# Own tokens stored with the halo inside, and GLU blocks in three equal pieces

## The chip, the cores and the metric

The kernel runs on all eight NeuronCores of one Trainium2 chip, the same program on each. The time is the device time of the slowest core in microseconds (us). A core has TensorE (PE, matmuls), VectorE (DVE), ScalarE (ACT), GpSimd (POOL) and SyncE (SP, which here only issues transfers); every engine works off its own instructions in order, and engines wait for each other by semaphores. TensorE writes its results to PSUM, eight banks of 512 columns of float32; ScalarE and VectorE read them there.

## The reference

One decoder layer on x of shape (4, 2048, 2048), with 16 learned meta tokens put in front of every sequence:

```python
hn = rms_norm(h, pre_norm_w)
z = hn @ w_in + b_in                      # 5120 columns
x_lru, g_lru, u_conf (2 x 1024), g_conf = split(z)
xc = causal_depthwise_conv(x_lru, width 4)
y_lru = rg_lru(xc, ...) * silu(g_lru)     # gated linear recurrence over time
v = u_conf[:1024] * sigmoid(u_conf[1024:])        # the GLU
v = causal_depthwise_conv(v, width 31)
v = silu(layer_norm(v)) @ pw_w + pw_b
y_conf = v * silu(g_conf)
y = concat(y_lru, y_conf) @ w_out
h = h + rms_norm(y, post_norm_w)          # meta tokens dropped
```

## The kernel before

Two cores share a sequence: each has 1024 own tokens and runs the recurrence also over 1040 tokens before them (for the first half of a sequence these are zeros and the meta tokens). Tokens come in 17 tiles, eight own ones (`i` 0 to 5, 7, 8), the halo (`i` 6: the last 32 tokens before the own ones) and eight of the tokens before. Own tokens are taken in eight phases: token 8n + q belongs to phase q, and a tile is one phase, 128 tokens.

For each tile ScalarE sums the squares of the tokens (`squares`, L642) and takes a root (`root`, L646), VectorE scales (`scale`, L889) into `HNB`, TensorE turns it (`transposes`, L330) into banks 6 and 7, and ScalarE and VectorE each copy half of it (`copy_t`, L651 and L895) into `HNT` (own tokens, 16 x 1024 columns) or `HNTP` (the tokens before, with the halo as its columns 1008 to 1040). Banks 6 and 7 are free for the next tile when both have copied. TensorE then multiplies weights with these columns, 16 matmuls of 128 rows summed in a bank (`proj`, L339).

The stages, in TensorE's order: the GLU blocks `j` 0 to 7 (128 channels each) while tokens still arrive; then the LRU branch, eight blocks with the input columns (`xp`, `xo`), the gate columns (`gate_g`), the width-4 convolution, the gates, and in between the width-31 convolution of the GLU's results (`conv31`); then the Conformer gate columns with layer norm; the pointwise projection; the output projection.

A GLU block has two halves `h` of 512 own tokens and the halo. For each, TensorE makes the sigmoid's columns (`ub`) in one bank and the linear ones (`ua`) in the next; ScalarE takes the sigmoid into `SG` (L657, halo L664), VectorE multiplies into `V` (L902, halo L913), eight phases of 132 columns with 4 halo columns ahead of each, and sets the halo's first two columns to zero on the cores of a first half (L918). SyncE ships `V` to device memory, from where the width-31 convolution fetches it by channels (`VP`). In blocks 2 to 7 half 0 has banks 2 and 3, half 1 banks 0 and 1 and the halo banks 4 and 5 (`u_bank`, L58), and a piece waits for the piece that had its bank before (`u_before`, L51). Blocks 0, 1 and the first half of 2 are made while the own tokens arrive, phase by phase (`glu_part`). From block 2 on the transposes of the tokens before stand between the groups of matmuls (`T_AT`).

The order on each engine is written by hand; there is no scheduler. ScalarE's and VectorE's instructions of the GLU stage stand in the same lists as the squares, roots and scales of the tiles, and a function of ScalarE that has another table loads it first (ACT_TABLE_LOAD).

Of the kernel before, what the change touches and what calls it, by code (L numbers as in the profile page):

```python
# [34 lines left out]
    "v_mu v_msq v_var v_sub v_cn v_pw v_tot v_sd2 v_rs2 v_res v_xlz "  # L35
# [48 lines left out]
def chain_free(S, kind, own, j, t):  # L84

    m = CHAIN.index((kind, own, j, t)) - 3
    if m < 0:
        return {-3: (S.v_v, u_n(7, 0)), -2: (S.a_ubh, 8), -1: (S.v_tr, 17)}[m]
    k2, o2, j2, t2 = CHAIN[m]
    return {"cv": S.v_xc, "r": S.a_r, "i": S.a_i}[k2], chain_n(o2, j2, t2)  # L90


def slot_free(S, n):

    if n < 0:
        return {-3: (S.a_ub, u_n(7, 1)), -2: (S.v_v, u_n(7, 1)), -1: (S.a_ub, u_n(7, 0))}[n]
# [32 lines left out]
def win_free(S, q):  # L129

    if q < 16:
        return (S.t_ubh if q % 2 == 0 else S.t_uah), q // 2 + 1
# [5 lines left out]
def build_program():  # L138
# [39 lines left out]
    with stack:  # L178
# [3 lines left out]
        SB_BYTES = 207 * 1024  # L182
# [38 lines left out]
        HNT = place("hnt", (KT, TO), BF16)  # L221
# [85 lines left out]
        def tr_dst(i, k0):  # L307
            if i == HALO:
                return HNTP[:, k0:k0 + 8, 1008:1040], 32
            if i < 9:  # L310
                o = (i - (i > HALO)) * 128
                return HNT[:, k0:k0 + 8, o:o + 128], 128
# [7 lines left out]
        def _(e):  # L320
# [12 lines left out]

            def win_wait(q):
# [7 lines left out]
            def glu_part(kind, j, i, n=1):  # L342
# [5 lines left out]
                if i == 4 and j == 1:  # L348
# [3 lines left out]
                ins = proj(q, PSB[u_bank(j, h) + (kind == "ua")][:, o:o + 128 * n],  # L352
                           lambda k: HNT[:, k, 128 * i:128 * (i + n)])
# [3 lines left out]
            def ub(j, h):  # L357
                e.wait_ge(S.a_ub, u_n(*u_before(j, h)))
                win_wait(win_q("ub", j))
                proj(win_q("ub", j), PSB[u_bank(j, h)], lambda k: HNT[:, k, 512 * h:512 * h + 512]).then_inc(S.t_ub, 1)  # L360

            def ua(j, h):
                e.wait_ge(S.v_v, u_n(*u_before(j, h)))
                win_wait(win_q("ua", j))
                proj(win_q("ua", j), PSB[u_bank(j, h) + 1], lambda k: HNT[:, k, 512 * h:512 * h + 512]).then_inc(S.t_ua, 1)
# [76 lines left out]
            def gate_g(j, h):  # L442
                bank = slot_bank(7 * j + 3 + h)
                win_wait(win_q("g", j))
                proj(win_q("g", j), bank, lambda k: HNT[:, k, 512 * h:512 * h + 512]).then_inc(S.t_g, 1)

            def xo(j, h, k0, k1):
                g = 7 * j + 5 + h
                bank = slot_bank(g) if k0 == 0 else PSB[g % 3]
                ins = proj(win_q("x", j), bank, lambda k: HNT[:, k, 512 * h:512 * h + 512], k0, k1)  # L450
# [33 lines left out]
            def conv31(g4):  # L484
# [3 lines left out]
                if g4 == 0:  # L488
                    e.wait_ge(S.v_vh, 8)
# [78 lines left out]
            for m in range(16):  # L568
# [9 lines left out]
                proj(win_q("gc", j), PSB[GC_BANK[m % 4]], lambda k: HNT[:, k, 512 * h:512 * h + 512]).then_inc(S.t_gc, 1)  # L578
# [57 lines left out]
        def _(e):  # L636
# [11 lines left out]
            def copy_t(i):  # L648
                e.wait_ge(S.t_tr, i + 1)
                dst, n = tr_dst(i, 0)  # L650
                e.activation(out=dst, in_=PST[TB][:, :, 0:n], func=AF.Copy).then_inc(S.a_tr, 1)  # L651

            def sigmoid_b(j, h):
                e.wait_ge(S.t_ub, u_n(j, h))
                if j >= 2:
                    e.wait_ge(S.v_v, u_n(j - 2, h))
                e.activation(out=SG[j % 2][:, 32 + 512 * h:544 + 512 * h], in_=PSB[u_bank(j, h)], func=AF.Sigmoid,  # L657
                             bias=vcol("b_in", 24 + j)).then_inc(S.a_ub, 1)
# [48 lines left out]
            for j in (3, 4):  # L707
                sigmoid_b(j, 0)
                sigmoid_b(j, 1)
# [3 lines left out]
                sigmoid_h(j)  # L713
# [3 lines left out]
            sigmoid_b(5, 0)  # L717
            sigmoid_b(5, 1)
            copy_t(14)
            copy_t(15)  # L720
            sigmoid_h(5)
            sigmoid_b(6, 0)
            sigmoid_b(6, 1)
            copy_t(16)
            sigmoid_h(6)
            sigmoid_b(7, 0)
            sigmoid_b(7, 1)
            sigmoid_h(7)
# [123 lines left out]
        def _(e):  # L852
# [613 lines left out]
```

## Time and profile before

| | |
|---|---|
| timed, median of 3 | 616.18 us (615.91 to 617.25) |
| profiled execution, span of the slowest core | 615.3 us |
| spans of the eight cores | 609.6 to 615.3 us |
| TensorE busy | 575.8 us, 94% of the span |
| VectorE, ScalarE, GpSimd busy | 340.3, 295.5, 85.8 us |
| time of the chain that ended last on TensorE | 85% |

The profiled execution is not one of the three timed ones; its own time is its span of 615.3 us, from the first to the last instruction of the slowest core, 0.9 us under the median. The page shows one core, the slowest; the trace holds all eight. Times in a timeline are us from the core's first instruction. A row of a timeline merges successive instructions of one line: start, length to the last end, engine, line, operation, what is written and read, shape and count. A matmul's row of 128x512 is 16 times the same columns against 16 pieces of weights. Some matmul records are missing (a row says x47 where 48 ran). "Idle" in brackets is the time in which the engine had nothing to run before the row, and what ended it; "issue" means that nothing the profile shows ended it.

### The profile page before, as it was taken

The page shows a single profiled execution, that of the slowest core. Times are in us where ns is not written, and L with a number is a line of the kernel's source. Part 1 is how long each engine was busy: PE and PEld are TensorE (multiplying, and loading weights), DVE is VectorE, ACT ScalarE, POOL GpSimd, SP SyncE. Part 2 cuts the span into 40 slices and gives each one's busy share as a digit, 9 for nine tenths or more (in the row PEclk, how much of TensorE's full clock was granted, in tenths as well). Part 3 has the DMA queues.
Part 4 walks back from the last instruction along what each step waited for, and adds up shares of the span by engine and source line. Part 5 has one row for each costly group of instructions (what it writes and reads, how often), then busy time and mean ns, then how long its engine had stood idle before and what let it go on. Part 6 is the DMA issues. An engine that isn't in the chain of part 4 may idle for free.

```text
span 615.3 us, 10932 instructions; the slowest of 8 cores (609.6 to 615.3 us)
## 1 busy us (share of the span) xinstructions
PE 575.8 (94%) x3815; PEld 317.3 (52%) x3872; DVE 340.3 (55%) x500; ACT 295.5 (48%) x450; POOL 85.8 (14%) x129
## 2 busy tenths in 40 slices
PE   4579899999999999999999999995999999999994
PEld 1567755555455555555565555542554444444442
DVE  4256455551124586878778686849327515344443
ACT  2349475651124757575766757337983004121211
POOL 1102001000102132231314131620210000000000
PEclk9999989999999999999999999997999999999998
DMA  8998999954899454444444452599997303444542
GB/s 182 235 225 232 229 225 236 229 108 88 150 182 157 79 105 79 78 77 79 77 78 81 80 97 55 82 163 167 163 157 161 135 1 126 148 138 136 159 160 93
DMA packets 30407, 83.57 MB, mean 136 GB/s; under 512 B 11249, under 2 KB 11377, under 8 KB 26993
## 3 DMA queue, kind: packets, MB, share of 16 engines
q0 software_dynamic: 11952, 43.52, 42.2%
q1 hardware_dynamic: 18402, 39.34, 21.1%
q8 instruction: 33, 0.54, 0.4%
q14 instruction: 20, 0.16, 0.1%
HBM read 115.82 MB, written 10.55 MB: 205 GB/s over the span
## 4 chain that ended last, share of the span: by engine, by line
PE 85%; DMA 7%; DVE 3%; issue 3%; ACT 2%; DVEq 0%; SPq 0%; ACTq 0%
PE ps L339 50%; PE ps L612 18%; DMA xs<-xo 7%; PE ps L603 4%; PE ps L467 4%; PE ps L494 3%; PE ps L330 2%; PE ps L477 1%; PE ps L481 1%; DVE c L1145 1%; PE ps L551 1%; PE ps L563 1%; ACT sprime L823 0%; DVE hnb L889 0%; DVE ip L1042 0%
## 5 line engine op out<-in xcount | busy, mean ns | idle before, releaser
L339 PE MATMUL ps<-hnt,win 128*128 128x512 bf16 (+3 forms) x1455 | 263.5, 335 | 16.7 <-ACT yc L805 6.6
L339 PEld LDWEIGHTS ps<-hnt,win 128*128 128x128 bf16 x1488 | 128.7, 99 | 130.6 <-issue 21.9
L845 ACT ACTIVATE jk<-ps 128x512 bf16<-128x512 f32 x32 | 19.1, 596 | 109.1 <-PE ps L612 108.8
L339 PE MATMUL ps<-hntp,win 128*128 128x346 bf16 (+2 forms) x576 | 66.0, 266 | 1.5 <-issue 1.3
L612 PE MATMUL ps<-wout,yl 128*128 128x512 bf16 x251 | 59.6, 379 | 0.3
L612 PE MATMUL ps<-wout,yc 128*128 128x512 bf16 x250 | 59.5, 379 | 0.3
L339 PEld LDWEIGHTS ps<-hntp,win 128*128 128x128 bf16 x576 | 42.8, 97 | 22.3 <-issue 1.7
L1205 DVE TENSOR_TENSOR outt<-ps,npost 128x512 f32<-128x512 f32 x32 | 22.0, 689 | 45.5 <-ACT jk L845 45.1
L1237 POOL DMA_DIRECT2D win<-w_in_r x36 | 19.2, 535 | 191.6 <-PE ps L339 114.3
L642 ACT ACTIVATE jk<-xs 128x2048 bf16<-128x2048 f32 (+1 forms) x17 | 32.4, 1906 | 20.8 <-DMA xs<-xo 18.7
L889 DVE SCALAR_TENSOR_TENSOR hnb<-xs,vecs,npre 128x2048 bf16<-128x2048 f32 (+1 forms) x17 | 39.9, 2350 | 1.8
L612 PEld LDWEIGHTS ps<-wout,yl 128*128 128x128 bf16 x256 | 25.1, 98 | 30.2
L612 PEld LDWEIGHTS ps<-wout,yc 128*128 128x128 bf16 x256 | 25.0, 98 | 30.3
L1245 POOL CAST xcbp<-xmp 128x346 bf16<-128x346 f32 (+1 forms) x24 | 30.9, 1289 | 24.3 <-DVE xmp L1022 24.1
L902 DVE SCALAR_TENSOR_TENSOR v<-ps,vecs,sg 128x512 bf16<-128x512 f32 x16 | 11.9, 748 | 37.5 <-PE ps L339 35.7
L467 PE MATMUL ps<-xl,dg__59 128*128 128x346 bf16 (+2 forms) x153 | 30.4, 336 | 0.4
L776 ACT ACTIVATE csq<-c 128x512 f32<-128x512 f32 x16 | 10.1, 630 | 38.7 <-DVE c L1088 38.7
L741 ACT ACTIVATE rp<-ps,vecs 128x346 f32<-128x346 f32 (+1 forms) x24 | 13.2, 549 | 30.5 <-DVE vecs L1051 16.6
L603 PE MATMUL ps<-st,pw 128*128 128x512 bf16 x126 | 27.7, 379 | 0.1
L339 PE MATMUL ps<-hnt,wine 128*128 128x512 bf16 x124 | 27.4, 379 | 0.2
L330 PE MATMUL ps<-ident,hnb 128*128 128x128 bf16 (+1 forms) x272 | 19.1, 227 | 8.1 <-DVE hnb L889 7.6
L657 ACT ACTIVATE sg<-ps,vecs 128x512 f32<-128x512 f32 x16 | 10.9, 687 | 32.8 <-PE ps L339 28.8
(129 smaller groups left out, 710.4 us busy)
## 6 DMA issues: line engine op xcount, KB each, us to landing
win<-w_in_r POOLq DMA_DIRECT2D x36, 512.0 KB, 8.6
dg<-taps POOLq DMA_DIRECT2D x16, 640.0 KB, 8.0
xs<-xo SPq DMA_DIRECT2D x8, 1024.0 KB, 12.6
xs<-xp SPq DMA_DIRECT2D x8, 1024.0 KB, 16.1
wout<-w_out POOLq DMA_DIRECT2D x16, 512.0 KB, 11.6
xe<-xo SPq DMA_DIRECT2D x8, 1024.0 KB, 5.7
out<-outt SPq DMA_DIRECT2D x32, 256.0 KB, 2.4
vd<-v SPq DMA_DIRECT2D x8, 264.0 KB, 9.5
```

Of the source, the lines that this page charges most:

```text
L330: ins = e.transpose(out=PST[TB + k // 8][:, k % 8, 0:n], in_=HNB[i % 3][0:n, k * 128:(k + 1) * 128], identity=ident[0:n, 0:n])
L339: ins = e.matmul(out, lhsT=WIN[win_slot(q)][:, k, :], rhs=rhs(k), start=(k == 0), stop=(k == KT - 1))
L467: ins = e.matmul(b[:, 0:n], lhsT=dg4[:, j * 4 + k, :], rhs=XL[j % 2][:, o + k:o + k + n], start=(k == 0), stop=(k == 3))
L494: ins = e.matmul(PSB[5][:, 128 * i:128 * i + 128], lhsT=DG[g4 % 2][:, 40 * i + 8 * m:40 * i + 8 * m + 8, :].rearrange("p a b -> p (a b)"), ...
L603: ins = e.matmul(PSB[PW_BANK[m % 8]], lhsT=PW[ci][:, co * 128:(co + 1) * 128], rhs=ST[:, ci, 4 * hh:4 * hh + 4, :].rearrange("p a b -> p ( ...
L612: return e.matmul(PSB[(i % 2) * 4 + dsl], lhsT=y[:, cc % 8, i * 128:(i + 1) * 128], rhs=WOUT[cc][:, dsl * 512:(dsl + 1) * 512], start=(cc ...
L642: e.activation(out=JK[0:n, :], in_=XS[i % 4][0:n, :], func=AF.Square, accum_out=SQ[i]).then_inc(S.a_sq, 1)
L845: e.activation(out=JK2, in_=PSB[(i % 2) * 4 + dsl], func=AF.Square, accum_out=OSQ[i][:, dsl:dsl + 1]).then_inc(S.a_osq, 1)
L889: e.scalar_tensor_tensor(out=HNB[i % 3][0:n, :], in0=XS[i % 4][0:n, :], scalar=RS[i], in1=NPRE[0:n, :], op0=ALU.mult, op1=ALU.mult).then_i ...
L1205: e.tensor_tensor(out=OUTT[i % 2][:, sl], in0=PSB[(i % 2) * 4 + dsl], in1=NPOST[:, sl], op=ALU.mult).then_inc(S.v_on, 1)
L1237: e.dma_start(out=WIN[win_slot(q)], in_=win_d[WIN_COL[q]]).then_inc(d_win[win_slot(q)], 16)
L1245: e.tensor_copy(out=(XCBO if own else XCBP)[:, t0:t0 + n], in_=(XO if own else XP)[:, t0:t0 + n]).then_inc(S.p_xcb, 1)
```

## The change

`HNT` becomes 16 x 8 x 132 columns: each phase has 4 halo columns ahead of its 128, the same layout as `V`. The halo tile is copied twice, to `HNTP` as before and to `HNT`. Wherever a half of 512 own tokens is multiplied, the matmul now reads four runs of 128 columns with 4 skipped between (`own_cols`). GLU blocks 0, 1 and 2 keep their halves and halo; blocks 3 to 7 take all 1056 columns in three pieces `p` of 352, which run over the phase borders (`HNTF` is the same memory without them). Piece `p` has banks 2p and 2p + 1. ScalarE and VectorE take three pieces of 352 (`sigmoid3`, `glu3`) instead of two halves and the halo.

```diff
 def u_n(j, h):
-    return {(0, 0): 1, (1, 0): 2, (2, 0): 3, (0, 1): 4, (1, 1): 5}.get((j, h), 2 * j + h + 1)
+    return {(0, 0): 1, (1, 0): 2, (2, 0): 3, (0, 1): 4, (1, 1): 5, (2, 1): 6}[(j, h)] if j < 3 else 3 * j + h - 2
 def u_before(j, h):
     if j < 2:
         return (0, 0) if (j, h) == (1, 1) else None
+    if j == 3:
+        return (2, 1 - h)
     return (1, h) if j == 2 else (j - 1, h)
 def u_bank(j, h):
...
-    return 0 if h == 1 else 2
+    if j == 2:
+        return 0 if h == 1 else 2
+    return 2 * h
...
-        HNT = place("hnt", (KT, TO), BF16)
+        HNT = place("hnt", (KT, NQ, 132), BF16)
+        HNTF = HNT.rearrange("p k q n -> p k (q n)")
...
+            def own_cols(h):
+                return lambda k: HNT[:, k, 4 * h:4 * h + 4, 4:132]
...
+            def ub3(j, p):
+                if j == 3 and p == 2:
+                    e.wait_ge(S.a_ubh, 3)
+                    e.wait_ge(S.a_ub, u_n(1, 1))
+                else:
+                    e.wait_ge(S.a_ub, u_n(*u_before(j, p)))
+                if j == 3 and p == 0:
+                    e.wait_ge(S.a_trh, 1)
+                    e.wait_ge(S.v_trh, 1)
+                win_wait(win_q("ub", j))
+                proj(win_q("ub", j), PSB[2 * p][:, 0:352], lambda k: HNTF[:, k, 352 * p:352 * p + 352]).then_inc(S.t_ub, 1)
...
-            for j in range(2, 8):
-                if j > 2:
-                    ub(j, 0)
-                    ua(j, 0)
-                ub(j, 1)
+            ub(2, 1)
+            ua(2, 1)
+            transposes(9)
+            halo(2)
+            for j in range(3, 8):
+                ub3(j, 0)
+                ua3(j, 0)
+                ub3(j, 1)
                 if T_AT[j][0] is not None:
                     transposes(T_AT[j][0])
-                ua(j, 1)
+                ua3(j, 1)
+                ub3(j, 2)
                 if T_AT[j][1] is not None:
                     transposes(T_AT[j][1])
-                halo(j)
+                ua3(j, 2)
...
             def copy_t(i):
                 e.wait_ge(S.t_tr, i + 1)
                 dst, n = tr_dst(i, 0)
+                if i == HALO:
+                    e.activation(out=HNT[:, 0:8, :, 0:4],
+                                 in_=PST[TB][:, :, 0:32].rearrange("p k (n q) -> p k q n", q=NQ),
+                                 func=AF.Copy).then_inc(S.a_trh, 1)
                 e.activation(out=dst, in_=PST[TB][:, :, 0:n], func=AF.Copy).then_inc(S.a_tr, 1)
```

VectorE's `copy_t` has the same second copy for the other eight of the 16 row groups. The waits for `V`, for weight slots and for free banks at the start of the LRU stage are renamed to the new pieces.

TensorE's order from the end of block 2 into block 3, before (`ps` and a number is a bank, `win4`, `win5` and `wine0`, `wine1` are weights of blocks 2 and 3, `hntp` the tokens before, of which 32 columns are the halo):

```order
L339 MATMUL ps0<-hnt_61,win4_67 128x512 [waits s_a_ub,s_d_win4]
L339 MATMUL ps0<-hnt_61,win4_67 128x512 x15
L339 MATMUL ps1<-hnt_61,win5_68 128x512 [waits s_v_v,s_d_win5]
L339 MATMUL ps1<-hnt_61,win5_68 128x512 x15
L330 MATMUL ps6<-ident_44,hnb0_99 128x128 [waits s_v_hb,s_a_tr,s_v_tr]
L330 MATMUL ps6<-ident_44,hnb0_99 128x128 x7
L330 MATMUL ps7<-ident_44,hnb0_99 128x128 x8
L339 MATMUL ps4<-hntp_62,win4_67 128x32 [waits s_a_tr,s_v_tr,s_a_ubh]
L339 MATMUL ps4<-hntp_62,win4_67 128x32 x15
L339 MATMUL ps5<-hntp_62,win5_68 128x32 [waits s_v_vh]
L339 MATMUL ps5<-hntp_62,win5_68 128x32 x15
L339 MATMUL ps2<-hnt_61,wine0_69 128x512 [waits s_a_ub,s_d_wine0]
```

Block 3 begins in bank 2, which the first half of block 2 had. The same engine from the same place on, in the changed kernel:

```order
L352 MATMUL ps4<-hntp_62,win4_67 128x32 [waits s_a_tr,s_v_tr,s_a_ubh]
L352 MATMUL ps4<-hntp_62,win4_67 128x32 x15
L352 MATMUL ps5<-hntp_62,win5_68 128x32 [waits s_v_vh]
L352 MATMUL ps5<-hntp_62,win5_68 128x32 x15
L352 MATMUL ps0<-hnt_61,wine0_69 128x352 [waits s_a_ub,s_a_trh,s_v_trh,s_d_wine0]
L352 MATMUL ps0<-hnt_61,wine0_69 128x352 x15
L352 MATMUL ps1<-hnt_61,wine1_70 128x352 [waits s_v_v,s_d_wine1]
L352 MATMUL ps1<-hnt_61,wine1_70 128x352 x15
L352 MATMUL ps2<-hnt_61,wine0_69 128x352 [waits s_a_ub,s_d_wine0]
L352 MATMUL ps2<-hnt_61,wine0_69 128x352 x15
L337 MATMUL ps6<-ident_44,hnb1_100 128x128 [waits s_v_hb,s_a_tr,s_v_tr]
L337 MATMUL ps6<-ident_44,hnb1_100 128x128 x7
```

Up to the halo of block 2 nothing moved. Block 3 now begins in bank 0, the bank of block 2's second half, and its transposes come after three pieces of 352 instead of three of 512.

ScalarE's order at the same place, in the changed kernel (`jk` are the squares, `vecs` from `vecs` the roots, `sg` the sigmoids, `hntp` the copies of turned tiles):

```order
L717 ACTIVATE sg1_77<-ps4,vecs_43 128x32 [waits s_t_ubh]
L681 ACTIVATE jk_102,vecs_43<-xs2_97 128x2048 [waits s_d_x2,s_a_sq]
L685 ACTIVATE vecs_43<-vecs_43 128x1 [waits s_v_sd] x2
L681 ACTIVATE jk_102,vecs_43<-xs3_98 128x2048 [waits s_d_x3,s_a_sq]
L681 ACTIVATE jk_102,vecs_43<-xs0_95 128x2048 [waits s_d_x0,s_a_sq]
L700 ACTIVATE sg0_76<-ps0,vecs_43 128x512 [waits s_t_ub,s_v_v]
L694 ACTIVATE hntp_62<-ps6 128x8x128 [waits s_t_tr]
L717 ACTIVATE sg0_76<-ps4,vecs_43 128x32 [waits s_t_ubh,s_v_vh]
L685 ACTIVATE vecs_43<-vecs_43 128x1 [waits s_v_sd] x2
L710 ACTIVATE sg1_77<-ps0,vecs_43 128x352 [waits s_t_ub,s_v_v,s_v_vh]
L710 ACTIVATE sg1_77<-ps2,vecs_43 128x352 [waits s_t_ub,s_v_v,s_v_vh]
```

Up to the roots behind the halo's sigmoid this list is the one before; only the sigmoids of block 3 are new in form. The sigmoid that empties bank 0 (L700) stands behind three squares and two roots.

## Rows read from the trace of the kernel before

**Rows 1.** The page: granted TensorE clock in 40 slices, and the chain that ended last

```profile
PEclk9999989999999999999999999997999999999998
...
PE 85%; DMA 7%; DVE 3%; issue 3%; ACT 2%; DVEq 0%; SPq 0%; ACTq 0%
```

**Rows 2.** Cores: span and mean granted clock

```profile
core 0: 615.3 us, clock 0.988
...
core 4: 613.9 us, clock 0.985
```

**Rows 3.** Waits of TensorE, core 0, whole span: total us, times, longest

```profile
PE ps L339 <- ACT yc L805: 6.6, 1, 6.6
...
PE ps L339 <- issue: 1.3, 2, 1.1
```

**Rows 4.** Timeline of TensorE, core 0, end of block 1 to block 4

```profile
74.92 0.63 PE L339 MATMUL ps<-hntp,win 128*128 128x32 bf16 x19
...
78.33 8.54 PE L339 MATMUL ps<-hnt,win 128*128 128x512 bf16 x31
86.70 1.06 PE L330 MATMUL ps<-ident,hnb 128*128 128x128 bf16 x16
87.59 0.97 PE L339 MATMUL ps<-hntp,win 128*128 128x32 bf16 x32
88.62 10.30 PE L339 MATMUL ps<-hnt,wine 128*128 128x512 bf16 x47
...
105.03 10.31 PE L339 MATMUL ps<-hnt,wine 128*128 128x512 bf16 x47
```

**Rows 5.** Timeline of ScalarE, core 0, up to the sigmoid of block 2

```profile
84.37 1.91 ACT L642 ACTIVATE jk<-xs 128x2048 bf16<-128x2048 f32 x1
...
86.47 1.91 ACT L642 ACTIVATE jk<-xs 128x2048 bf16<-128x2048 f32 x1
...
88.49 1.28 ACT L657 ACT_TABLE_LOAD   x1
89.78 0.69 ACT L657 ACTIVATE sg<-ps,vecs 128x512 f32<-128x512 f32 x1
```

**Rows 6.** Timeline of TensorE, core 4, block 2

```profile
79.25 7.07 PE L339 MATMUL ps<-hnt,win 128*128 128x512 bf16 x32
...
87.04 0.96 PE L339 MATMUL ps<-hntp,win 128*128 128x32 bf16 x32
```

**Rows 7.** Timeline of ScalarE, core 4, sigmoid of block 2

```profile
90.91 0.69 ACT L657 ACTIVATE sg<-ps,vecs 128x512 f32<-128x512 f32 x1
```

**Rows 8.** An idle on core 4; stretches of cores 4, 4, 0 (busy; PEclk; DMA share, GB/s)

```profile
36.19 3.57 PE L339 MATMUL ps<-hnt,win 128*128 128x128 bf16 x32 [3.10 <-DVE hnt L895]
...
33.20:36.10 2.90, 0.00 (x0) 0.00 (x0) 0.91 (x3) 2.44 (x4) 0.00 (x0) 0.86 1.04 267
36.20:42.10 5.90, 5.90 (x56) 5.90 (x57) 2.26 (x1) 1.97 (x3) 0.53 (x1) 0.50 1.01 243
42.20:46.00 3.80, 3.80 (x41) 2.76 (x39) 3.31 (x4) 0.94 (x2) 0.00 (x0) 1.00 0.87 201
...
424.90:429.90 5.00, 5.00 (x12) 1.69 (x13) 5.00 (x6) 5.00 (x14) 0.00 (x0) 0.50 1.01 165
```

**Rows 9.** Timeline of TensorE, core 0, LRU stage: 16 matmuls of 346 columns

```profile
198.04 2.51 PE L339 MATMUL ps<-hntp,win 128*128 128x346 bf16 x16
200.39 0.38 PE L477 MATMUL ps<-xcbo,wga 128*128 128x512 bf16 x1
```

**Rows 10.** Timeline of core 0: the halo tile's copy, and the first width-31 convolution

```profile
62.09 0.28 DVE L895 COPY hntp<-ps 128x256 bf16<-128x256 bf16 x1
...
62.53 1.05 PE L330 MATMUL ps<-ident,hnb 128*128 128x128 bf16 x16 [0.50 <-DVE hntp L895]
...
178.70 1.29 PE L494 MATMUL ps<-vp,dg 128*128 128x128 bf16 x20
179.82 3.62 PE L339 MATMUL ps<-hnt,win 128*128 128x512 bf16 x15
```

**Rows 11.** Timeline of VectorE, core 0, block 4: copy of a turned tile

```profile
116.34 0.69 DVE L895 COPY hntp<-ps 128x1024 bf16<-128x1024 bf16 x1 [0.20 <-PE ps L330]
```

More of the change, by code:

```diff
@@ L129, in win_free @@
 def win_free(S, q):
+    if q < 6:
+        return (S.t_ubh if q % 2 == 0 else S.t_uah), q // 2 + 1
     if q < 16:
-        return (S.t_ubh if q % 2 == 0 else S.t_uah), q // 2 + 1
+        return (S.t_ub if q % 2 == 0 else S.t_ua), u_n(q // 2, 2)
     if q < 32:
@@ L332, in transposes, with half @@
                 ins.then_inc(S.t_tr, 1)
+            def half(bank):
+                return bank.rearrange("p (q n) -> p q n", q=4)
+            def own_cols(h):
+                return lambda k: HNT[:, k, 4 * h:4 * h + 4, 4:132]
             def win_wait(q):
@@ L364, in ua, with ua3 @@
                 win_wait(win_q("ua", j))
-                proj(win_q("ua", j), PSB[u_bank(j, h) + 1], lambda k: HNT[:, k, 512 * h:512 * h + 512]).then_inc(S.t_ua, 1)
+                proj(win_q("ua", j), half(PSB[u_bank(j, h) + 1]), own_cols(h)).then_inc(S.t_ua, 1)
+            def ub3(j, p):
[9 more added lines that the diff above has]
+                proj(win_q("ub", j), PSB[2 * p][:, 0:352], lambda k: HNTF[:, k, 352 * p:352 * p + 352]).then_inc(S.t_ub, 1)
+            def ua3(j, p):
+                if j == 3 and p == 2:
+                    e.wait_ge(S.v_vh, 3)
+                    e.wait_ge(S.v_v, u_n(1, 1))
+                else:
+                    e.wait_ge(S.v_v, u_n(*u_before(j, p)))
+                win_wait(win_q("ua", j))
+                proj(win_q("ua", j), PSB[2 * p + 1][:, 0:352],
+                     lambda k: HNTF[:, k, 352 * p:352 * p + 352]).then_inc(S.t_ua, 1)
             def halo(j):
@@ L444, in gate_g @@
                 win_wait(win_q("g", j))
-                proj(win_q("g", j), bank, lambda k: HNT[:, k, 512 * h:512 * h + 512]).then_inc(S.t_g, 1)
+                proj(win_q("g", j), half(bank), own_cols(h)).then_inc(S.t_g, 1)
             def xo(j, h, k0, k1):
@@ L449, in xo @@
                 bank = slot_bank(g) if k0 == 0 else PSB[g % 3]
-                ins = proj(win_q("x", j), bank, lambda k: HNT[:, k, 512 * h:512 * h + 512], k0, k1)
+                ins = proj(win_q("x", j), half(bank), own_cols(h), k0, k1)
                 if k1 == KT:
@@ L488, in conv31 @@
                 if g4 == 0:
[L489 removed]
+                    e.wait_ge(S.v_v, u_n(7, 2))
                 else:
@@ L657, in sigmoid_b, with sigmoid3 @@
                 e.activation(out=SG[j % 2][:, 32 + 512 * h:544 + 512 * h], in_=PSB[u_bank(j, h)], func=AF.Sigmoid,
+                             bias=vcol("b_in", 24 + j)).then_inc(S.a_ub, 1)
+            def sigmoid3(j, p):
+                e.wait_ge(S.t_ub, u_n(j, p))
+                if j < 5:
+                    e.wait_ge(S.v_v, u_n(j - 2, 1))
+                    e.wait_ge(S.v_vh, j - 1)
+                else:
+                    e.wait_ge(S.v_v, u_n(j - 2, p))
+                e.activation(out=SG[j % 2][:, 352 * p:352 * p + 352], in_=PSB[2 * p][:, 0:352], func=AF.Sigmoid,
                              bias=vcol("b_in", 24 + j)).then_inc(S.a_ub, 1)
@@ L1327, in ship_v @@
             def ship_v(j):
-                e.wait_ge(S.v_v, u_n(j, 1))
+                e.wait_ge(S.v_v, u_n(j, 1 if j < 3 else 2))
                 e.wait_ge(S.v_vfix, j + 1)
```

81 lines of the change are left out of this document (48 added, 33 removed).

## The prediction

> **What bounds the kernel now.** I read the page first. The chain that ended last is TensorE for 85% of the span, and from the fifth of the 40 slices on TensorE is granted full speed but for three dips [rows 1]. So a microsecond that TensorE loses between two matmuls is a microsecond of the result, unless a later stage waits for something else. Second, the spans of the cores: core 0 takes 615.3 us, core 4 613.9 [rows 2]; they do the same work, and differ by when the first tokens arrive. Third, the waits of TensorE on core 0: behind the start-up it is short of work for the 1.3 us put down to "issue" and for one wait of 6.6 us on ScalarE in the stage of the Conformer gate columns [rows 3], and for hardly anything else. Fourth, its timeline through the GLU stage, where the change sits [rows 4]: a block of 64 wide matmuls, two groups of transposes and 32 halo matmuls follows the other without a gap. Fifth, ScalarE and VectorE in the same stretch, for how late their results are where no one waits for them yet [rows 5, 6, 11]. The sum is made against this execution: its slowest core has 615.3 us, 0.9 under the median of the three timed runs (616.18). I add my difference to that median. About 0.2% (1.2 us) is what a measurement of this kernel can tell from no change.
>
> **What goes: the halo matmuls of blocks 3 to 7.** 32 of them take 0.97 us from the first start to the last end and 19 take 0.63, so one more costs 0.34 / 13 = 0.026 us, and 32 hold TensorE for 0.83 us [rows 4]. Two starts at the same place of successive blocks are 88.62 and 105.03, a period of 16.41 us. A group of transposes takes 87.59 - 86.70 = 0.89. Then 64 matmuls of 512 columns take 16.41 - 0.83 - 2 x 0.89 = 13.80 us, 0.2156 each.
>
> **What comes: 96 matmuls of 352 columns a block.** No row has 352. 16 of 346 columns take 200.39 - 198.04 = 2.35 us, 0.1469 each [rows 9]. The slope to 512 is (0.2156 - 0.1469) / 166 = 0.00041 us a column, so one of 352 takes 0.1494 and 96 take 14.34. The block goes from 14.63 to 14.34: 0.29 us less, over five blocks **-1.45 us**. All of it stands on TensorE's path. At the end of block 7 the short halo matmuls also leave the engine without queued work: the smaller of the two "issue" waits is 1.3 - 1.1 = 0.2 us, and I take it as gone: **-0.2 us**. The longer one, 1.1 us among the halo matmuls of blocks 0 and 1 on this core, is in code that stays.
>
> **The two new copies of the halo tile.** ScalarE and VectorE each copy 32 tokens a second time, into the phase layout, ahead of the copy that the next transposes wait for. On VectorE that copy starts at 62.09 and lasts 0.28, and TensorE, which is waiting, goes on at 62.53 [rows 10]. The new one has as many elements in a finer order; I take **+0.3 us** for it, between nothing and twice that.
>
> **The new wait, in front of block 3.** This is the term that decides. Before, block 3 began in bank 2, whose sigmoid ran long ago (block 2, first half). Now its first piece goes to bank 0, which the second half of block 2 has only just filled, and the matmul waits for that half's sigmoid. On ScalarE this sigmoid stands behind two squares of 1.91 us and a table load of 1.28: it starts at 89.78 and ends at 90.47 [rows 5]. TensorE is through with the halo of block 2 at 87.59 + 0.83 = 88.42 [rows 4]. So on core 0 it would stand **2.05 us**. On core 4 it is through at 87.04 + 0.83 = 87.87, and the sigmoid starts at 90.91 and, at the same 0.69, ends at 91.60 [rows 6, 7]: **3.73 us**. Core 0 has less only because its block 2 ran slowly: its 32 wide matmuls took 8.54 us [rows 4] where core 4's took 7.07 [rows 6]. Behind the waiting matmul stands everything that TensorE still has to do, and no other engine runs short of something to give it meanwhile. The second matmul group of block 3 needs the GLU of block 2, one instruction of VectorE behind the sigmoid, while the first group itself takes 2.4 us: hidden. Pieces 1 and 2 wait for bank 2 and for the halo in bank 4, long done.
>
> **The clock behind the wait.** Such an idle has a price of its own in this trace. On core 4 TensorE idled 3.10 us until 36.19, and from 36.20 to 42.10 it was granted 0.50, the lower of its two levels (1.2 GHz instead of 2.4); then 1.00 [rows 8]. Half of 5.9 us is 2.95 lost. On core 0, behind the long wait of the gate stage, 424.90 to 429.90 was at 0.50: 2.5 lost [rows 8]. The smallest such loss is the 8.54 - 7.07 = 1.5 us of core 0 in block 2, after 1.1 us of idle among short matmuls. The lower end is nothing, if the clock holds. The idle to come (2 to 3.7 us) is nearest to the first row, so I take **+2.7 us**.
>
> **What moves and costs nothing.** The transposes come earlier in a block: after three pieces and after five, 7.2 and 12.8 us behind its start, where they came at 10.3 and 14.7. The tightest is the second group of block 4: 16.12 us of block 3 and 12.84 more, 28.96 behind the start of block 3, at 119.4 or later if that starts at 90.5. It needs VectorE's copy of the group before, which runs from 116.34 to 117.03 [rows 11] behind the normalising of two token tiles. If it stays there, the cover is 2.4 us, and would be only 0.3 without the new wait. Sigmoids and GLUs are three short instructions a block where there were two long ones and a short one, on engines that wait for TensorE here. Window loads are freed by the last piece instead of the halo, at nearly the same place in the block.
>
> **The strided reads.** 832 matmuls of 512 columns (64 in block 2, 256 for each of the LRU gate, the LRU input and the Conformer gate) now read four runs of 128 with 4 columns skipped between them. No row shows that. From below it is nothing; from above it is four separate matmuls of 128. Twenty of these in the width-31 convolution, whose reads start 0 to 4 columns into rows of 132, take 179.82 - 178.70 = 1.12 us, 0.056 each [rows 10]. Four cost 0.224, 0.0084 more than one of 512: at most 7.0 us in all. I take nothing, by the convolution: its starts are off in the same way, and 0.056 is what the slope gives for 128 columns (0.2156 - 384 x 0.00041 = 0.057). The Trainium skill speaks against the change here ("SBUF — State Buffer", section "Specifications (TRN2)"): memory lines have 16 bytes, and "each cross to a new line pays a penalty". A run of 128 columns that starts 8 bytes into such a line touches 17 lines where it touched 16. By that rule each wide matmul would pay for four more lines; the convolution's rows show no such pay, and by them the term is nothing.
>
> **The sum.** Core 4: 613.9 + 3.73 + 2.7 + 0.3 - 1.45 - 0.2 = 619.0. Core 0: 615.3 + 2.05 + 2.7 + 0.3 - 1.65 = 618.7. The slowest core goes from 615.3 to 619.0, +3.7, so the median goes to **619.9 us**.
>
> **Rivals.**
> *The wait comes, the clock holds.* Core 4 then ends at 616.3 and core 0 at 616.0, +1.0: 617.2. For it: over the 2.9 us of core 4's idle the granted clock was still 0.86 in the mean [rows 8], so it fell only late, and an idle of 2 us may end before that. Against it: it did fall there, and on core 0 after 1.1 us of idle among short matmuls. 10%.
> *The wait does not bite, and the kernel is faster.* Core 0: 615.3 + 0.3 - 1.65 = 613.95, -1.35: 614.8. It needs ScalarE to reach the sigmoid of block 2 some 2 us sooner on core 0 and 3.7 on core 4, at the latest when TensorE ends the halo. Nothing in the change touches what stands ahead of it on ScalarE. 6%.
> *The strided reads cost.* At a quarter of the bound, 0.002 us each, 832 add 1.7 us to the forecast: 621.6. With the wait absent this alone would make the kernel slower from 1.6 us on. The line rule above would be its mechanism. 6%.
>
> **How the numbers follow.** The forecast with wait and clock has 78%; its own range is 618.4 to 620.5, with the clock term between 1.5 and 2.95 and the copies between 0 and 0.6. The range reaches down towards the second case and up to the third: 616.9 to 621.8. Faster than 614.95: the 6% of the second rival. Within: 8%, most of the first rival, whose 617.2 lies just inside the bound of 617.4. Slower: 86%.
>
> **What would show it.** In the changed profile: a wait of TensorE on a sigmoid in front of block 3, about 2 us on a core whose block 2 was slow and 3.7 on the others; a granted clock of 0.50 for some 3 to 6 us behind it; a block period of 16.1 us from block 4 on; matmuls of 512 columns 0.2156 us apart as before. I am wrong if TensorE goes into block 3 without a gap, if it does but at full clock, or if wide matmuls in the LRU stage are further apart.

## The result and the profile after

The changed kernel takes 619.63 us (median of five executions, 619.07 to 620.15), the kernel before in the same series 617.25. Its ratio to the kernel before is 1.0054, with a 95% interval of 1.004 to 1.0068: slower by 2.5 to 4.2 us. Ratios are taken over undisturbed executions, so they are not quite quotients of medians. The prediction was 619.9.

The profiled execution has a span of 618.1 us on its slowest core. First the page's row of the granted clock and its chain, which answer to [rows 1]:

```profile
PEclk9998999999999999999999999996999999999998
...
PE 85%; DMA 7%; issue 3%; DVE 2%; ACT 2%; DVEq 0%; SPq 0%; ACTq 0%
```

TensorE is still 85% of the chain; the page's slices of 15.4 us are too coarse to show the fall of the clock that is met below. Next the spans of the cores, which answer to [rows 2]:

```profile
core 0: 613.1 us, clock 0.984
core 1: 617.6 us, clock 0.986
...
core 5: 618.0 us, clock 0.985
core 6: 618.1 us, clock 0.983
```

Other cores are last than before. Which core comes last is decided ahead of block 3: the three last ones (1, 5 and 6) start the halo of block 2 at 86.31 to 86.78 us, the other five at 82.36 to 83.38, and this order differs from one execution to the next. So the comparison has to be made from a fixed place of the program, the end of the halo of block 2. Waits of TensorE on core 6, answering to [rows 3]; columns are total us, times, longest:

```profile
PE ps L352 <- ACT yc L858: 6.6, 1, 6.6
...
PE ps L352 <- ACT sg L700: 4.1, 1, 4.1
...
PE ps L337 <- DVE hntp L951: 0.6, 1, 0.6
PE ps L352 <- issue: 0.2, 1, 0.2
```

The wait of the gate stage is the old one. The second row is new, on the tile SG that the sigmoids write. The timeline of TensorE on the same core shows its place, and answers to [rows 4, 6]; columns are start, length, engine, line, operation, and in brackets the idle before it:

```profile
78.98 7.07 PE L352 MATMUL ps<-hnt,win 128*128 128x512 bf16 x32
...
86.78 0.96 PE L352 MATMUL ps<-hntp,win 128*128 128x32 bf16 x32
91.80 8.93 PE L352 MATMUL ps<-hnt,wine 128*128 128x352 bf16 x48 [4.06 <-ACT sg L700]
...
107.13 9.71 PE L352 MATMUL ps<-hnt,wine 128*128 128x352 bf16 x64
...
123.23 2.55 PE L352 MATMUL ps<-hnt,wine 128*128 128x352 bf16 x16
```

Four things are to be read here. The 32 strided matmuls of block 2 take 7.07 us, as the unstrided ones did. Block 3 begins after an idle of 4.06 us. Its first 48 matmuls take 8.93 us, where 48 at full clock take 7.32 (a row of the filled wait below). And from there a block has a period of 123.23 - 107.13 = 16.10 us, where it had 16.41.

ScalarE on core 6, the same stretch, answering to [rows 5, 7]:

```profile
85.24 1.91 ACT L681 ACTIVATE jk<-xs 128x2048 bf16<-128x2048 f32 x1
...
87.33 1.91 ACT L681 ACTIVATE jk<-xs 128x2048 bf16<-128x2048 f32 x1
...
89.36 1.28 ACT L700 ACT_TABLE_LOAD   x1
90.65 0.69 ACT L700 ACTIVATE sg<-ps,vecs 128x512 f32<-128x512 f32 x1
```

The sigmoid ends at 90.65 + 0.69 = 91.34; TensorE starts 0.46 us later, and 0.46 to 0.47 on all eight cores. Busy time and granted clock of core 6 in three stretches, answering to [rows 8]; columns are the stretch, its length, busy time of PE, PEld, DVE, ACT and POOL, granted clock, DMA share and GB/s:

```profile
88.10:91.60 3.50, 0.00 (x0) 0.00 (x0) 0.31 (x2) 3.47 (x5) 0.00 (x0) 1.00 0.99 189
91.70:95.10 3.40, 3.30 (x12) 1.76 (x13) 2.44 (x6) 2.31 (x5) 0.00 (x0) 0.50 0.98 222
95.20:98.50 3.30, 3.30 (x24) 2.17 (x23) 3.19 (x3) 1.84 (x2) 0.00 (x0) 1.00 1.00 247
```

While TensorE stands on this core, the clock is still granted in full. It is at 0.50, the lower of its two levels (1.2 GHz), about when TensorE begins again, and back at 1.00 some 3.4 us later. On core 5 the low stretch begins 0.9 us ahead of the block and is twice as long; its timeline's row of the block's start, and then that stretch with the columns as above:

```profile
91.58 10.21 PE L352 MATMUL ps<-hnt,wine 128*128 128x352 bf16 x48 [4.30 <-ACT sg L700]
```

```profile
90.70:97.40 6.70, 5.82 (x20) 2.93 (x21) 5.12 (x8) 3.86 (x7) 0.00 (x0) 0.50 1.00 234
```

On all eight cores the idle is 4.06 to 4.30 us, and the clock falls on all eight: four show the short stretch (1, 2, 6, 7), four the long one (0, 3, 4, 5). From the end of the halo of block 2, counted 0.82 us behind the first start of its row, to the first matmul of the LRU stage it is 83.46 to 85.20 us, 84.24 in the mean, where it was 79.78 on every core before. This stretch is the GLU stage of the experiments below.

### The profile page after: what moved, and what is told of

Its sections match the earlier page's. It is cut to its first block, busy times and chain, and to the rows that moved or that the text cites. A ratio compares the mean times of both kernels' runs of the same rounds, so it can differ in the third digit from the quotient of the medians.

```text
span 618.1 us, 10980 instructions; the slowest of 8 cores (613.1 to 618.1 us)
## 1 busy us (share of the span) xinstructions
PE 579.1 (94%) x3851; PEld 331.1 (54%) x3872; DVE 340.6 (55%) x501; ACT 295.6 (48%) x451; POOL 85.7 (14%) x129
## 4 chain that ended last, share of the span: by engine, by line
PE 85%; DMA 7%; issue 3%; DVE 2%; ACT 2%; DVEq 0%; SPq 0%; ACTq 0%
PE ps L352 50%; PE ps L651 18%; DMA xs<-xo 7%; PE ps L506 4%; PE ps L642 4%; PE ps L533 3%; PE ps L337 2%; PE ps L520 1%; PE ps L516 1%; DVE hnb L942 1%; DVE c L1214 1%; PE ps L590 1%; PE ps L602 1%; ACT sprime L876 0%; PE ps L543 0%
## 5 line engine op out<-in xcount | busy, mean ns | idle before, releaser
L352 PE MATMUL ps<-hnt,win 128*128 128x512 bf16 (+3 forms) x1584 | 270.2, 328 | 15.6 <-ACT yc L858 6.6
L352 PEld LDWEIGHTS ps<-hnt,win 128*128 128x128 bf16 x1584 | 139.2, 100 | 123.8 <-issue 20.8
L352 PE MATMUL ps<-hntp,win 128*128 128x346 bf16 (+2 forms) x480 | 63.1, 284 | 0.4 <-issue 0.2
L352 PEld LDWEIGHTS ps<-hntp,win 128*128 128x128 bf16 x480 | 40.1, 97 | 20.7 <-issue 0.5
L352 PE MATMUL ps<-hnt,wine 128*128 128x352 bf16 x192 | 31.1, 324 | 4.1 <-ACT sg L700 4.1
L969 DVE SCALAR_TENSOR_TENSOR v<-ps,vecs,sg 128x352 bf16<-128x352 f32 x15 | 8.7, 583 | 33.4 <-PE ps L352 33.4
L352 PEld LDWEIGHTS ps<-hnt,wine 128*128 128x128 bf16 x192 | 19.1, 101 | 14.5 <-issue 4.1
```

The lines of the kernel that those rows point to most:

```text
L352: ins = e.matmul(out, lhsT=WIN[win_slot(q)][:, k, :], rhs=rhs(k), start=(k == 0), stop=(k == KT - 1))
```

## The experiments

My theory after the result: four terms make the difference. The wait for the sigmoid in bank 0 costs TensorE 4.3 us, the clock behind it 2.0 in the mean, the second halo copy 0.3, and the 352-column pieces give back nearly 2. The layout costs nothing. The rivals: it is the strided layout that makes the time, or the pieces do, or the wait has another cause than that sigmoid. Each kernel was timed against the kernel before on its own chip.

| kernel | us, median | ratio to before, 95% interval |
|---|---|---|
| the change | 619.63 | 1.0054 [1.004, 1.0068] |
| other banks | 612.98 | 0.9972 [0.9958, 0.9986] |
| layout alone | 616.12 | 1.002 [1.0003, 1.0037] |
| wait filled with matmuls | 616.75 | 1.003 [1.0018, 1.0042] |
| sigmoid ahead of the squares | 616.67 | 1.0032 [1.002, 1.0044] |
| other banks, halo copy on GpSimd | 613.19 | 0.9962 [0.9947, 0.9976] |
| the same, and one place of VectorE's order | 613.12 | 0.9964 [0.9948, 0.9979] |
| other banks, one place of VectorE's order | 613.21 | 0.9966 [0.995, 0.9982] |
| other banks, both places of VectorE's order | 612.32 | 0.9949 [0.993, 0.9968] |
| before, with two more copies | 614.18 | 0.999 [0.9973, 1.0006] |

**Other banks.** The pieces of block 3 to 7 go to banks 2, 0 and 4 instead of 0, 2 and 4, so that the first piece meets the bank whose sigmoid ran long ago. (The special case of block 3 and the end conditions of the chains follow; all uses of 2 * p become the function.)

```diff
 def u_bank(j, h):
     if j == 2:
         return 0 if h == 1 else 2
-    return 2 * h
+    return (2, 0, 4)[h]
```

> The changed kernel with the banks of the three pieces turned: piece 0 in banks 2 and 3, piece 1 in 0 and 1, piece 2 in 4 and 5. Block 3 then begins in the bank that the first half of block 2 left long ago, and the piece that needs bank 0 comes 4.8 us later, when the sigmoid of block 2's second half (4.2 us behind the halo in the changed kernel, release included) has just ended. My theory (the loss is the wait for that sigmoid and the clock that falls in it): no wait over 0.5 us in front of block 3, no granted clock of 0.50 there, 77.8 to 78.3 us from the end of block 2's halo to the first LRU matmul on every core (79.8 before, 83.5 to 85.2 in the changed kernel), and a time of 613.5 to 615.0 us. Rival 1 (the pieces or the strided reads themselves cost): the wait is gone but the stage stays over 79.8 us and the time at or above 616. Rival 2 (the wait only moves to piece 1): an idle of 1 us or more 4.8 us behind the halo, a time of 616 to 618.

Measured: 0.9972, so this kernel is faster than the kernel before and than the change. TensorE goes from the halo into block 3 without idle on every core, the wait does not move on to the second piece either, and the clock holds there. The first bank is thus the cause of the loss, with ScalarE's list as it stands; layout, pieces and list are the same here and do not cost that time. (That another list would take the same wait away is shown further down, where the sigmoid moves.) On six cores the GLU stage takes 78.0 to 78.7 us; core 6 has 80.0 and core 4 82.2. TensorE, VectorE and ScalarE of core 4 show why, around block 5:

```profile
133.05 1.05 PE L335 MATMUL ps<-ident,hnb 128*128 128x128 bf16 x16 [2.25 <-DVE hntp L949]
...
126.93 2.35 DVE L940 SCALAR_TENSOR_TENSOR hnb<-xs,vecs,npre 128x2048 bf16<-128x2048 f32 x1
...
129.46 2.35 DVE L940 SCALAR_TENSOR_TENSOR hnb<-xs,vecs,npre 128x2048 bf16<-128x2048 f32 x1
131.73 0.58 DVE L967 SCALAR_TENSOR_TENSOR v<-ps,vecs,sg 128x352 bf16<-128x352 f32 x1
132.22 0.68 DVE L949 COPY hntp<-ps 128x1024 bf16<-128x1024 bf16 x1
...
123.05 1.91 ACT L679 ACTIVATE jk<-xs 128x2048 bf16<-128x2048 f32 x1 [5.90 <-DMA xs<-xp]
```

The squares of token tile 16 waited 5.90 us for its tokens; VectorE's two normalisings of 2.35 us followed, and the copy that the second transposes of block 5 wait for stood behind both. The 2.25 us of idle were followed by a fall of the clock there. The prediction gave the same group of block 4 a cover of 0.3 us once the new wait is gone; here, on a core whose tokens are late, the group of block 5 has none.

**Layout alone.** The kernel before with rows of 132 columns a phase and strided reads of 4 x 128, without the second copy of the halo and without the pieces of 352.

```diff
-        HNT = place("hnt", (KT, TO), BF16)
+        HNT = place("hnt", (KT, NQ, 132), BF16)
...
-                proj(win_q("g", j), bank, lambda k: HNT[:, k, 512 * h:512 * h + 512]).then_inc(S.t_g, 1)
+                proj(win_q("g", j), half(bank), own_cols(h)).then_inc(S.t_g, 1)
```

> The kernel before with nothing but the layout: own tokens in rows of 132 columns, so that all matmuls of 512 own columns read four runs of 128 with 4 columns between; halves and halo in the GLU blocks as before, no second copy of the halo. My theory (strided reads are free): wide matmuls 0.2158 us apart, 79.8 us for the GLU blocks 3 to 7, a time within 0.2% of the kernel before, about 616.2. Rival (each run pays for its line borders): up to 0.008 us more for each of about 1150 wide matmuls, a time between 617.5 and 625. What the run also tells: whether the third LRU block keeps its 28.99 us, which is 28.36 in the changed kernel.

Measured: 1.002, with an interval that just leaves 1 out. Inside the trace nothing answers to it: the GLU stage is 79.78 us on all cores and the LRU blocks have 25.76, 28.36, 29.00 and 28.36, as before. No stage shows a cost of the strides. Where the 0.2% lies, if it is there, is not shown: what stands ahead of block 3 varies by some us between cores and executions.

**The wait filled.** The changed kernel with 20 matmuls of 512 columns, whose result nobody reads, into bank 2 ahead of block 3. They fill the time in which TensorE would idle.

```diff
             halo(2)
+            e.wait_ge(S.a_ub, u_n(2, 0))
+            win_wait(win_q("ub", 3))
+            for k in range(20):
+                e.matmul(PSB[2], lhsT=WIN[win_slot(win_q("ub", 3))][:, k % KT, :], rhs=own_cols(0)(k % KT), start=True, stop=True)
             for j in range(3, 8):
```

> The changed kernel with 20 matmuls of 512 columns, whose results nobody reads, in front of block 3, in bank 2: TensorE works through the wait instead of idling. My theory (the wait and the clock each have their own price): block 3 starts as late as in the changed kernel, 4.2 to 4.6 us behind the halo of block 2, but at full clock, so blocks 3 to 7 take 77.8 us on every core instead of 79.2 to 80.8, and the time falls by 1.4 to 3 us against the changed kernel, to about 617.5. Rival (the fall of the clock costs nothing, the wait is all): the time stays at 619.6. Rival 2 (the clock falls for another reason than idling): granted clock of 0.50 behind the filler too, 619.6 or more.

Measured: 1.003, against 1.0054 for the change; the two intervals still touch, so it is the trace that decides. TensorE on core 6:

```profile
85.30 0.96 PE L352 MATMUL ps<-hntp,win 128*128 128x32 bf16 x32
86.11 4.48 PE L457 MATMUL ps<-hnt,wine 128*128 128x512 bf16 x20
90.43 7.32 PE L352 MATMUL ps<-hnt,wine 128*128 128x352 bf16 x48
```

The filler occupies 90.43 - 86.11 = 4.32 us, the time of the wait, and the 48 matmuls behind it take 7.32 instead of the 8.62 to 10.22 of the eight cores behind the idle. The clock stays at 1.00 through the GLU stage on all cores. The stage is 82.17 to 82.32 us, against 84.24 in the mean with the idle: the fall of the clock costs 2.0 us in the mean (1.3 to 2.9 by the 48 matmuls), the wait the rest, and useless work in this wait is cheaper than idling in it.

**The sigmoid first.** The changed kernel with the sigmoid of block 2's second half ahead of the two squares on ScalarE; the banks stay.

```diff
+            sigmoid_b(2, 1)
             squares(11)
             squares(12)
...
-            sigmoid_b(2, 1)
```

> The changed kernel with one change in ScalarE's list: the sigmoid of block 2's second half stands ahead of the squares of tiles 11 and 12 instead of behind them. Banks as in the changed kernel. My theory (the place of that sigmoid on ScalarE sets the wait): it ends about 4 us sooner, the wait in front of block 3 falls from 4.2 us to under 1, the clock does not fall, and the time comes to 613.8 to 615.5, like that of the kernel with the banks turned. The two squares and the roots of tiles 11 and 12 come 2 us later; the transposes that need them (second of block 3, first of block 4) have more than that in hand. Rival (the wait is for something else than that sigmoid, for instance the second halo copy or the weights): the wait and the 619.6 stay.

Measured: 1.0032. By the ratios that is some 1.4 us under the change where 4 to 6 were expected, so most of the gain did not come. Core 2, TensorE and then VectorE:

```profile
82.32 2.55 PE L352 MATMUL ps<-hnt,wine 128*128 128x352 bf16 x16 [0.27 <-issue]
87.12 6.61 PE L352 MATMUL ps<-hnt,wine 128*128 128x352 bf16 x32 [2.25 <-DVE v L958]
...
85.94 0.15 DVE L932 TENSOR_SCALAR vecs<-vecs 128x1 f32<-128x1 f32 x1 [1.94 <-ACT jk L681]
86.11 0.75 DVE L958 SCALAR_TENSOR_TENSOR v<-ps,vecs,sg 128x512 bf16<-128x512 f32 x1
```

The wait for the sigmoid is gone, and its successor stands one group of matmuls further on: the second group goes to the next bank of the same pair, which VectorE's GLU has to empty, and the GLU stands in VectorE's list behind an instruction that waits for the second square. I had moved one list and not looked at the other. The idle of 2.25 us is there on all eight cores, and the clock fell behind it on two only. So two edits take the wait for the sigmoid away, another first bank and another place in ScalarE's list, but only the first leaves none in block 3.

**The halo copy on GpSimd.** Other banks, with the second halo copy made by GpSimd from the plain halo tile.

```diff
-                if i == HALO:
-                    e.activation(out=HNT[:, 0:8, :, 0:4],
-                                 in_=PST[TB][:, :, 0:32].rearrange("p k (n q) -> p k q n", q=NQ),
-                                 func=AF.Copy).then_inc(S.a_trh, 1)
...
-                if i == HALO:
-                    e.tensor_copy(out=HNT[:, 8:16, :, 0:4],
-                                  in_=PST[TB + 1][:, :, 0:32].rearrange("p k (n q) -> p k q n", q=NQ)).then_inc(S.v_trh, 1)
...
+            for k0 in (0, 8):
+                e.tensor_copy(out=HNT[:, k0:k0 + 8, :, 0:4],
+                              in_=HNTP[:, k0:k0 + 8, 1008:1040].rearrange("p k (n q) -> p k q n", q=NQ)).then_inc(S.a_trh, 1)
```

> The other banks, with the second halo copy taken off ScalarE and VectorE and made by GpSimd out of the plain halo tile, which nobody waits for until block 3. My theory of the copies (+0.3 us): the transposes behind the halo tile wait 0.50 for VectorE again instead of 0.63 to 0.81, and the kernel is 0.3 us under the other banks alone, 612.7. Theory of the third LRU block: its 28.99 us before and 28.36 after hang on the number of instructions ahead of it on ScalarE and VectorE, one more each in the changed kernel. This kernel has the old number again, so by it the third block is 28.99 here and the 0.3 us are lost again, 613.3. Rival: they hang on the GLU in three pieces, and the block stays at 28.36.

Measured: 0.9962; against the other banks alone (0.9972) the intervals overlap. The trace decides on the term. TensorE on core 1, and GpSimd's copies:

```profile
62.43 1.05 PE L335 MATMUL ps<-ident,hnb 128*128 128x128 bf16 x16 [0.50 <-DVE hntp L941]
...
62.42 3.29 POOL L1330 COPY hnt<-hntp 128x256 bf16<-128x256 bf16 x2 [3.03 <-DVE hntp L941]
```

The wait is 0.4 to 0.5 us on all cores again, as in [rows 10]; in the changed kernel it was 0.6 to 0.8 on seven of them. GpSimd's 3.29 us stand beside work that no one waits for. The third LRU block is a surprise: 28.71 us, neither of the two values expected. It is taken up in the last section.

**VectorE's order at one place**, and the same beside the halo copy on GpSimd. The normalising of token tile 16 goes behind the copy of tile 14.

```diff
                 scale(i)
-                scale(i + 1)
+                if j == 3:
+                    scale(i + 1)
             glu3(5, 0)
             copy_t(14)
+            scale(16)
             glu3(5, 1)
```

> The other banks with VectorE's new order alone: the normalising of token tile 16 stands behind the copy of tile 14. My theory (the cover of the second group of transposes of block 5 was eaten by normalising that waits for late tokens): the wait of 1.7 to 2.3 us in the transposes of tile 15 is gone on the cores where the tokens come late, the GLU stage is 77.9 to 78.5 on all eight, and the slowest core loses 1 to 3 us less there: 612.2. Rival: the copy of tile 14 waits for the late tile 15 as well, whose normalising still stands ahead of it, and half of the wait stays: 612.8.

> Both edits, the halo copy on GpSimd and VectorE's new order (normalising of token tile 16 behind the copy of tile 14). All cores: no wait in front of block 3, none of the transposes of tile 15, a GLU stage of 77.9 to 78.4, no clock dip in it: 612.0, by 0.3 to 1.0 under the other banks alone, if the third LRU block keeps 28.36; 612.6 if it is 28.99.

Measured: 0.9966 alone, 0.9964 with the copy on GpSimd; no gain over the other banks that the intervals could show. Alone, the GLU stage is 77.9 to 78.6 on all eight cores. With the GpSimd copy seven have 77.9 to 78.3, but core 2 has 80.6. The wait stood there in the second transposes of block 4, the very ones that the prediction had named as the tightest, where this edit changed nothing. TensorE, VectorE and ScalarE of core 2:

```profile
114.76 1.05 PE L335 MATMUL ps<-ident,hnb 128*128 128x128 bf16 x16 [2.33 <-DVE hntp L941]
...
108.64 2.35 DVE L935 SCALAR_TENSOR_TENSOR hnb<-xs,vecs,npre 128x2048 bf16<-128x2048 f32 x1
...
111.17 2.35 DVE L935 SCALAR_TENSOR_TENSOR hnb<-xs,vecs,npre 128x2048 bf16<-128x2048 f32 x1
113.44 0.58 DVE L959 SCALAR_TENSOR_TENSOR v<-ps,vecs,sg 128x352 bf16<-128x352 f32 x1
113.93 0.68 DVE L941 COPY hntp<-ps 128x1024 bf16<-128x1024 bf16 x1
...
104.75 1.91 ACT L678 ACTIVATE jk<-xs 128x2048 bf16<-128x2048 f32 x1 [3.84 <-DMA xs<-xp]
```

The pattern is that of block 5: late tokens, two normalisings in a row, and the copy behind both.

**VectorE's order at both places.** Other banks, with the same split at both.

```diff
                 copy_t(10 + 2 * (j - 3))
+                if j == 4:
+                    scale(14)
                 glu3(j, 1)
...
                 scale(i)
-                if j == 3:
-                    scale(i + 1)
             glu3(5, 0)
```

> The other banks, with VectorE's new order at both places: the normalising of token tile 14 behind the copy of tile 12, and that of tile 16 behind the copy of tile 14. My theory: with the earlier place mended too, the 2.3 us that the transposes of tile 13 stood on one core where tile 14 came late (the run with the copy on GpSimd and one place mended) are gone, and the GLU stage is 77.8 to 78.6 on all eight cores whenever the tokens come. The time is 612 to 613: the late cores have no GLU wait left, but start-up sets which core is last. Rival: with the normalising moved, a later wait takes the place (tile 14's own transposes, in block 5), of 0.5 us or more on late cores.

Measured: 0.9949, the lowest ratio of all; the whole kernel is 2.0 to 4.3 us faster than the kernel before. The GLU stage takes 77.88 to 78.10 us on all eight cores, without a wait in it. The latest core, 5: TensorE, and VectorE's normalising, copy, normalising:

```profile
116.83 1.06 PE L335 MATMUL ps<-ident,hnb 128*128 128x128 bf16 x16
...
110.39 2.35 DVE L940 SCALAR_TENSOR_TENSOR hnb<-xs,vecs,npre 128x2048 bf16<-128x2048 f32 x1
...
113.16 0.68 DVE L949 COPY hntp<-ps 128x1024 bf16<-128x1024 bf16 x1
...
114.01 2.35 DVE L940 SCALAR_TENSOR_TENSOR hnb<-xs,vecs,npre 128x2048 bf16<-128x2048 f32 x1
```

The copy is done 3.0 us ahead of the transposes. That it beats the other banks alone is shown for the waits, not for the time: the intervals of the two overlap.

**The kernel before with two more copies.** One more instruction on ScalarE and one on VectorE: a copy of the halo tile into memory that nobody reads.

```diff
+                if i == HALO:
+                    e.activation(out=DUP[:, 0:8, :], in_=PST[TB][:, :, 0:26], func=AF.Copy)
                 e.activation(out=dst, in_=PST[TB][:, :, 0:n], func=AF.Copy).then_inc(S.a_tr, 1)
...
+                if i == HALO:
+                    e.tensor_copy(out=DUP[:, 8:16, :], in_=PST[TB + 1][:, :, 0:26])
                 e.tensor_copy(out=dst, in_=PST[TB + 1][:, :, 0:n]).then_inc(S.v_tr, 1)
```

> The kernel before with one more instruction on ScalarE and one on VectorE: a second copy of the halo tile (26 of its 32 tokens) into memory that no one reads. By my price of the copies the transposes behind it wait 0.3 us longer. If the third LRU block's 28.99 us hang on the number of instructions ahead of it, it is 28.36 here and the kernel gains 0.3 net, 615.9 against 616.2; if they hang on the GLU in three pieces, it stays at 28.99 and the kernel loses 0.3.

Measured: 0.999, no difference that the interval can tell. The trace tells more: the transposes behind the halo tile wait 0.6 to 0.7 us instead of 0.4 to 0.5, and the third LRU block has 28.36 us instead of 28.99 on all eight cores. So the 0.63 us that the changed kernel gained there do not come from its GLU or its layout; one more instruction ahead on each of two engines has the same effect.

## Why the prediction came out

The time was 619.63 where 619.9 was predicted, but the sum holds by errors that cancel.

- **The wait in front of block 3** came at its place, with its releaser, on every core, and the other banks show that it is the cause. Its size was short: the rows' idle is 4.06 to 4.30 us, and counted as the sum counts it, from 0.83 us behind the first start of the halo's row, 4.2 to 4.4, where the sum had 3.73 for core 4. The step that failed is "through at 87.87, and the sigmoid ends at 91.60": it let TensorE start when the sigmoid ends, and TensorE starts 0.46 us behind that end; 3.73 and 0.46 are the 4.2 of core 4, and four other cores have 0.24 more because TensorE was through sooner there. The Trainium skill ("Perfetto Trace Analysis", section "DVE / Act Engine Instruction (TENSOR_ADD, Activation, etc)") says that the profiler's end of an instruction comes before its semaphore update has reached the other engines; the trace agrees, with an end at 91.34 and a start at 91.80 on core 6. The 2.05 us of core 0 did not occur: they hung on a block 2 run at the low clock, and no core had that in this execution.
- **The clock** fell on all cores, as forecast against the first rival. Its price was 2.0 us in the mean, where the sum had 2.7. The step that failed is the choice of the nearest row: the idle of 3.10 us in [rows 8] was followed by a low stretch of 5.9 us. Four of the eight cores lost 2.2 to 2.9 us, much as that row had it; the other four had a low stretch of only some 3.4 us, after an idle longer than that one, and lost 1.3 to 1.7.
- **The pieces of 352 columns.** Their spacing was 0.1494 us by the slope, and a block period of 16.12 was expected; 16.10 to 16.11 was measured. With the gap of 0.2 at the stage's end the sum had -1.65; in the kernel with VectorE's order at both places, where nothing waits, the GLU stage is 77.88 to 78.10 against 79.78: -1.7 to -1.9.
- **The second halo copy**: +0.3 was predicted. The wait behind it was 0.4 to 0.5 us before and 0.6 to 0.8 behind the change, on seven cores each, so 0.2 to 0.3 more, and it is 0.4 to 0.5 again with the copy on GpSimd.
- **The strided reads**: nothing was predicted, and nothing is seen: 7.07 us for 32 of them in block 2, and the same LRU blocks with the layout alone. The rule of the Trainium skill on lines of 16 bytes ("SBUF — State Buffer", section "Specifications (TRN2)") does not show in these matmuls: in four runs of 128 they take what they took in one of 512.
- **The transposes**: the prediction gave the second group of block 4 a cover of 2.4 us with the wait and 0.3 without. With the wait filled or idle no core lost anything there; without it, late cores lost 2.33 us at this group (the halo copy on GpSimd and one place of VectorE's order) and 2.25 at the same group of the next block (other banks). What it missed is that the cover depends on when a core's tokens arrive; it was read on one core of one execution.
- **The LRU stage** was left at its old time, and it took 0.63 us less. No step of the prediction had looked there.

The books from the end of block 2's halo to the LRU stage: +4.3 for the wait, +2.0 for the clock and -1.9 for the pieces is +4.4; measured is 84.24 - 79.78 = +4.46. With +0.3 for the copy and -0.63 in the LRU stage it is +4.1 us for the kernel, near the upper end of the 2.5 to 4.2 that the ratio gives. The prediction had +3.7: its wait was too small, its clock too dear, and the LRU's gain was missing. That it came within 0.3 us of the time was luck; that the time grew, and by what, was not.

## What to carry to other kernels

When the order of buffers is changed, look at the first buffer of the new order and at who releases it last in the old one: the same three banks in another order made the difference between 3.3 us lost and 1.7 gained. A wait on the bounding engine is paid more than once: the release that comes after the other engine's end, then the clock behind it; if it cannot be avoided, work in it that nobody needs was cheaper here than an idle. And a move ahead in one engine's list is worth only as much as the next list allows: the sigmoid put first handed the wait to VectorE, and the removed wait laid bare a copy that stood behind two normalisings.

## What the runs showed of the hardware that I had not expected

**An engine's list has places where it stands still for a quarter to half a microsecond, and they move with the number of instructions.** In the kernel before, in the third LRU block, two rows of core 0, ScalarE and VectorE:

```profile
237.93 0.63 ACT L776 ACTIVATE csq<-c 128x512 f32<-128x512 f32 x1 [0.72 <-DVE c L1088]
...
242.91 1.06 DVE L1022 TENSOR_SCALAR xmp<-ps,vecs 128x348 f32<-128x348 f32 x2 [0.46 <-DVE ip L1037]
```

The same two places in the kernel before with two more copies:

```profile
231.65 0.63 ACT L779 ACTIVATE csq<-c 128x512 f32<-128x512 f32 x1 [0.44 <-DVE c L1093]
...
236.28 1.07 DVE L1027 TENSOR_SCALAR xmp<-ps,vecs 128x348 f32<-128x348 f32 x2
```

And with the halo copy on GpSimd:

```profile
229.32 0.63 ACT L822 ACTIVATE csq<-c 128x512 f32<-128x512 f32 x1 [0.44 <-DVE c L1147]
...
234.30 1.07 DVE L1081 TENSOR_SCALAR xmp<-ps,vecs 128x348 f32<-128x348 f32 x2 [0.46 <-DVE ip L1096]
```

ScalarE's idle is 0.28 us longer in the kernel before, and VectorE's 0.46 us come between two instructions of its own, with no other engine as the releaser. With both the block takes 28.99 us, with VectorE's alone 28.71, with neither 28.36. The kernel with the GpSimd copy has exactly as many instructions ahead on VectorE as the kernel before, and VectorE's pause is there; on ScalarE it has six more (waits of the pieces' sigmoids), and ScalarE's is gone. So the place in the list decides, shown by adding one instruction and by taking one away. What happens at such a place is not shown. The Trainium skill ("Advanced Engine Details and Errata", section "ISA Cache") says that an engine's instruction cache has only two lines of 256 instructions; a pause while the next line is fetched would fit, but that is a guess, as no run here shows where a line ends.

**The same idle had two prices.** Late in an idle of 4.06 to 4.30 us and behind it the granted clock was low for some 3.4 us on four cores and some 6.8 on the other four. The loss is about half of the part in which TensorE works: on core 5 it worked 5.82 us of the long stretch, and its 48 matmuls took 10.21 - 7.32 = 2.89 us longer; on core 6 it worked 3.30 us of the short one, and they took 1.61 longer. On the four cores with the long stretch the clock fell 0.9 to 2.3 us ahead of TensorE's start, on the other four between 0 and 0.75 us ahead of it. Core 2 has the earliest fall of these four; its first row of block 3, and its low stretch:

```profile
88.05 8.62 PE L352 MATMUL ps<-hnt,wine 128*128 128x352 bf16 x48 [4.30 <-ACT sg L700]
...
87.40:90.70 3.30, 2.65 (x10) 1.41 (x11) 2.06 (x6) 2.85 (x6) 0.00 (x0) 0.50 1.04 213
```

What sets the moment of the fall and the length of the stretch is not shown.
